# Attention sums of an eight-core transformer kernel, computed with the exponentials as the stationary operand

### What is the reference?

```python
# top-k: 8 query heads share one key and value head of 64; each query keeps 512 keys
s = jnp.einsum('bqhd,bqkd->bqhk', qb, ks).astype(f32) * scale
pr = jax.nn.softmax(jnp.where(valid, s, NEG_INF), axis=-1)
out_a = jnp.einsum('bqhk,bqkd->bqhd', pr.astype(vs.dtype), vs)
# differential: 4 heads, two softmaxes each, values of width 128, causal
a = probs(q1b, k1) - lam * probs(q2b, k2)
ob = jnp.einsum('bhqs,bshe->bqhe', a.astype(v.dtype), v)
ob = rms_norm(ob, subln, SUBLN_EPS) * (1.0 - lambda_init)
merged = jnp.concatenate([out_a, ob], axis=-1)
mix = merged @ w_out
```

### What does the change do?

The exponentials are now the stationary operand, in tiles of 128 keys by 128 queries, and the values with a column of ones behind them move: 129 columns in the differential attention, 65 in the top-k one. Sums come out with a query in each row, and their denominator in the last column. VectorE takes a reciprocal per row and scales; the differential attention's sum of squares is taken per row on ScalarE. TensorE then transposes the result back (four transposes a block) into a bank of the ring that is free, and ScalarE copies it out. The matrix of ones, the logarithms and exponentials at full width, and GpSimd's part in both attentions go. Values are stored with rows of 66 and 130 elements.

```diff
         for c in (2 * h, 2 * h + 1):
             n = 4 * c + 4
             segs.append(([("BE", c, hd, j) for j in range(n)], [("BV", c, hd, j) for j in range(n)],
-                         [(0, ("B1", c, hd)), (2, ("B2", c, hd)), (4, ("BQ", c, hd)), (5, ("B3", c, hd))]))
+                         [(0, ("B1", c, hd)), (2, ("BQ", c, hd)), (4, ("B3", c, hd)), (8, ("B4", c, hd))]))
     for g in paired(segs):
...
         segs.append(([("AE", i, j) for j in range(i + 1)], [("AV", i, j) for j in range(i + 1)],
-                     [(0, ("AF", i)), (1, ("AG", i)), (2, ("AH", i))]))
+                     [(0, ("AF", i)), (2, ("AH", i))]))
...
+    def aside(self):
+        return self.next("aside", [b for b in self.ring if self.held.get(b, ()) is not None])
...
+        def head_sum(qb, e):
+            if qb < 3:
+                return bank(6 + e)[:, 130 * qb:130 * qb + 129]
+            return bank(3)[:, 130 * e:130 * e + 129]
...
                     e_ = eX[e_buf(e_of(s))]
-                    for e in range(2):
-                        mm(bank(6 + e)[:, t0:512], vd[hd % 2][:, j, :], e_[:, e, 0:n], j == 0, j == 4 * c + 3)
-                    for e in range(2):
-                        g = mm(bank(3)[64 * e:64 * e + 64, t0:512], ones[:, 0:64], e_[:, e, 0:n], j == 0, j == 4 * c + 3)
+                    for qb in range(t0 // 128, 4):
+                        for e in range(2):
+                            opens = j == 0 and (qb == 0 or (qb == 3 and e == 0))
+                            closes = j == 4 * c + qb and (qb == 2 or (qb == 3 and e == 1))
+                            g = mm(head_sum(qb, e), e_[:, e, qb * 128 - t0:qb * 128 - t0 + 128], vd[hd % 2][:, j, 0:129],
+                                   opens, closes)
                     g.then_inc(sems["ev"], 1)
-                elif k == "B3":
+                elif k == "B4":
                     banks_free(s)
-                    pe.wait_ge("s2", V("m2", s))
-                    mm(bank(A.bank[s][0]), ones, sq2[:], True, True).then_inc(sems["m2"], 1)
+                    pe.wait_ge("b3n", V("b3n", ("B3",) + s[1:]))
+                    b = bank(A.bank[s][0]).bitcast(BF16)
+                    for qb in range(4):
+                        g = pe.op(eng.transpose(out=b[:, qb * 128:(qb + 1) * 128], in_=on[:, qb * 128:(qb + 1) * 128], identity=ident))
+                    g.then_inc(sems["m2"], 1)
...
                     for e in range(2):
-                        g = mm(bank(6 + e), VA[:, j, e * 64:e * 64 + 128], e_[:, e, :], j == 0, j == i)
+                        for a in range(4):
+                            g = mm(bank(6 + e)[:, 66 * a:66 * a + 65], e_[:, e, a * 128:(a + 1) * 128], VA[:, j, 0:65],
+                                   j == 0 and a == 0, j == i and a == 3)
                     g.then_inc(sems["ev"], 1)
+                elif k == "AH":
+                    n = V("ar", ("AF", s[1]))
+                    banks_free(s)
+                    pe.wait_ge("ar", n)
+                    b = bank(A.bank[s][0]).bitcast(BF16)
+                    for a in range(4):
+                        g = pe.op(eng.transpose(out=b[:, a * 128:(a + 1) * 128], in_=qo[n % 2][:, a * 128:(a + 1) * 128], identity=ident))
+                    g.then_inc(sems["qt"], 1)
...
-                elif k == "AF":
-                    n = V("axl", s)
-                    r = rd[n % 2]
-                    if n > 2:
-                        act.wait_ge("af", n - 2)
-                    act.wait_ge("b3", V("b3", ("B3", s[1] // 8 * 2 + 1, 3)))
-                    act.wait_ge("ev", N("ev", s))
-                    fn(r[0:64, :], bank(6)[64:128, :], AF.Ln)
-                    fn(r[64:128, :], bank(7)[0:64, :], AF.Ln).then_inc(sems["axl"], 1)
-                elif k == "AG":
-                    n = V("ax", s)
-                    act.wait_ge("axl", n)
-                    fn(rd[n % 2][:], rd[n % 2][:], AF.Exp, -1.0).then_inc(sems["ax"], 1)
-                elif k == "B1":
-                    n = V("bl", s)
-                    act.wait_ge("ev", N("ev", s))
-                    fn(dl[:], bank(3), AF.Ln).then_inc(sems["bl"], 1)
-                    act.wait_ge("bl", n)
-                    act.wait_ge("b1m", n - 1)
-                    fn(fa[2][0:64, :], dl[0:64, :], AF.Exp, -1.0)
-                    fn(fa[3][64:128, :], dl[64:128, :], AF.Exp, -1.0).then_inc(sems["bx"], 1)
+                elif k == "AH":
+                    q = (s[1] % 8) * 128
+                    act.wait_ge("qt", V("qt", s))
+                    fn(QA[s[1] // 8][:, :, q:q + 128], bank(A.bank[s][0]).bitcast(BF16)[:, 0:512].rearrange("p (a n) -> p a n", a=4),
+                       AF.Copy).then_inc(sems["af"], 1)
                 elif k == "BQ":
                     n = V("s2", s)
                     act.wait_ge("b1o", n)
-                    act.wait_ge("m2", n - 1)
-                    fn(sq2[:], ob[:], AF.Square, float(128.0 ** -0.5)).then_inc(sems["s2"], 1)
+                    act.wait_ge("b3l", n - 1)
+                    for qb in range(4):
+                        x = slice(qb * 128, (qb + 1) * 128)
+                        g = fn(sq2[:, x], ob[:, x], AF.Square, float(128.0 ** -0.5), accum_out=ss[:, qb:qb + 1])
+                    g.then_inc(sems["s2"], 1)
                 elif k == "B3":
+                    n = V("b3x", s)
+                    act.wait_ge("s2", n)
+                    act.wait_ge("b3n", n - 1)
+                    fn(rs4, ss, AF.Ln, bias=epsb[:, 1:2]).then_inc(sems["b3l"], 1)
+                    act.wait_ge("b3l", n)
+                    fn(rs4, rs4, AF.Exp, -0.5).then_inc(sems["b3x"], 1)
+                elif k == "B4":
                     n = V("b3", s)
+                    x, before = N("od", s)
                     act.wait_ge("m2", n)
-                    act.wait_ge("b3", n - 1)
-                    for name in ("ms0", "ms1"):
-                        act.wait_ge(name, N(name, s))
-                    fn(fb[:], bank(A.bank[s][0]), AF.Ln, bias=epsb[:, 1:2]).then_inc(sems["b3l"], 1)
-                    act.wait_ge("b3l", n)
-                    fn(fb[:], fb[:], AF.Exp, -0.5).then_inc(sems["b3x"], 1)
+                    act.wait_ge(f"bs{x}", before)
+                    fn(od[x][:], bank(A.bank[s][0]).bitcast(BF16)[:, 0:512], AF.Copy).then_inc(sems["b3"], 1)
...
+                    acc = pair2(6)[:, :, 0:264].rearrange("p e (a n) -> p e a n", a=4)
                     dve.wait_ge("ev", N("ev", s))
                     if n > 2:
-                        dve.wait_ge("af", n - 2)
-                    for e in range(2):
-                        p = slice(64 * e, 64 * e + 64)
-                        g = dve.op(eng.tensor_copy(out=ra[n % 2][p, :], in_=bank(6 + e)[p, :]))
-                    g.then_inc(sems["ar"], 1)
+                        dve.wait_ge("qt", n - 2)
+                    for name in ("ms0", "ms1"):
+                        dve.wait_ge(name, N(name, s))
+                    dve.op(eng.reciprocal(out=r, in_=acc[:, :, :, 64])).then_inc(sems["rk"], 1)
+                    dve.wait_ge("rk", n)
+                    tt(qo[n % 2][:].rearrange("p (a e n) -> p e a n", a=4, e=2), acc[:, :, :, 0:64],
+                       r.unsqueeze(3).to_broadcast([128, 2, 4, 64]), ALU.mult).then_inc(sems["ar"], 1)
                 elif k == "B1":
+                    n = V("b1", s)
+                    r = rc.rearrange("p (e q) -> p e q", e=2)
+                    near = pair2(6)[:, :, 0:390].rearrange("p e (q n) -> p e q n", q=3)
+                    last = bank(3)[:, 0:260].rearrange("p (e n) -> p e n", e=2)
+                    P = fa[:].rearrange("p e (q n) -> p e q n", q=4)
                     dve.wait_ge("ev", N("ev", s))
-                    dve.wait_ge("b1o", V("b1", s) - 1)
-                    dve.op(eng.tensor_copy(out=fa[0][:], in_=bank(6)))
-                    dve.op(eng.tensor_copy(out=fa[1][:], in_=bank(7))).then_inc(sems["b1"], 1)
-                elif k == "B2":
-                    n = V("b2", s)
-                    dve.wait_ge("by", n)
+                    dve.wait_ge("b1o", n - 1)
+                    dve.wait_ge("lam", 8)
+                    dve.op(eng.reciprocal(out=r[:, :, 0:3], in_=near[:, :, :, 128])).then_inc(sems["b1r"], 1)
+                    dve.op(eng.reciprocal(out=r[:, :, 3], in_=last[:, :, 128])).then_inc(sems["b1r"], 1)
+                    dve.wait_ge("b1r", 3 * n - 1)
+                    ts(rc[:, 4:8], rc[:, 4:8], neglam, ALU.mult).then_inc(sems["b1r"], 1)
+                    dve.wait_ge("b1r", 3 * n)
+                    tt(P[:, :, 0:3, :], near[:, :, :, 0:128], r[:, :, 0:3].unsqueeze(3).to_broadcast([128, 2, 3, 128]), ALU.mult)
+                    tt(P[:, :, 3, :], last[:, :, 0:128], r[:, :, 3:4].to_broadcast([128, 2, 128]), ALU.mult).then_inc(sems["b1"], 1)
                     dve.wait_ge("b1", n)
-                    tt(fa[0][:], fa[0][:], fa[2][:], ALU.mult)
-                    tt(fa[1][:], fa[1][:], fa[3][:], ALU.mult).then_inc(sems["b1m"], 1)
```

(115 more changed lines are left out.)

5 lines of the change are left out of this document (2 added, 3 removed).

### Where does the old version spend its time?

How to read it: one execution, slowest core, us unless ns; L and a number is a source line. 1 busy time by engine, 2 the same in 40 slices (tenths; PEclk the granted TensorE clock), 3 DMA queues, 4 the chain that set the end, 5 groups by cost and what they waited for, 6 DMA issues and landing times.

```text
span 3264.5 us, 40124 instructions; the slowest of 8 cores (3242.9 to 3264.5 us)
## 1 busy us (share of the span) xinstructions
PE 2997.9 (92%) x15216; PEld 1284.3 (39%) x15216; DVE 1718.2 (53%) x2567; ACT 1402.5 (43%) x1874; POOL 639.5 (20%) x844
## 2 busy tenths in 40 slices
PE   7999798988899979999789999989997999989996
PEld 2444333333334434433223444434443445534442
DVE  2215798349789968622378423651136314664115
ACT  2111365545466655566566314641110216753114
POOL 0011132111212241201110101350020101342014
PEclk9999899999999999999899999999998999999998
DMA  7568543458433434523544744545589644647432
GB/s 134 77 104 174 129 81 80 100 118 179 92 65 69 74 49 85 115 59 83 113 105 107 141 78 95 114 63 87 90 147 214 135 76 109 160 128 136 76 62 75
DMA packets 173054, 341.02 MB, mean 104 GB/s; under 512 B 63552, under 2 KB 83776, under 8 KB 172864
## 3 DMA queue, kind: packets, MB, share of 16 engines
q0 software_dynamic: 55456, 190.41, 36.5%
q1 hardware_dynamic: 117408, 148.06, 15.5%
HBM read 465.88 MB, written 62.91 MB: 162 GB/s over the span
## 4 chain that ended last, share of the span: by engine, by line
PE 69%; DVE 12%; ACT 7%; DMA 5%; issue 4%; POOL 2%; SPq 1%; DVEq 0%; POOLq 0%; ACTq 0%
PE pp L1166 69%; DVE hn L1577 3%; ACT eX L1417 2%; DVE t L1574 2%; DVE I L1577 2%; DVE mk L1582 1%; DMA vO<-vs 1%; DVE stg L1668 1%; DMA qk_s<-stg 1%; SPq L1922 1%; DMA rope<-rope 1%; DVE act L1574 1%; ACT eO L1417 1%; POOL h L1857 1%; ACT rdo L1417 1%
## 5 line engine op out<-in xcount | busy, mean ns | idle before, releaser
L1166 PE MATMUL pp<-hn,w 128*128 128x512 bf16 x7232 | 1641.5, 383 | 84.5 <-DVE hn L1577 34.2
L1166 PEld LDWEIGHTS pp<-hn,w 128*128 128x128 bf16 x7232 | 694.5, 98 | 974.5 <-issue 87.1
L1166 PE MATMUL pp<-act,w 128*128 128x512 bf16 x2816 | 673.2, 382 | 13.2 <-DVE act L1574 7.9
L1574 DVE TENSOR_TENSOR act<-sg,pp 128x512 bf16<-128x512 f32 x352 | 240.4, 685 | 656.9 <-PE pp L1166 633.6
L1417 ACT ACTIVATE sg<-pp 128x512 f32<-128x512 f32 x416 | 246.5, 595 | 729.4 <-PE pp L1166 723.6
L1166 PEld LDWEIGHTS pp<-act,w 128*128 128x128 bf16 x2816 | 250.6, 98 | 326.4 <-issue 58.8
L1417 ACT ACTIVATE eX<-pp 128x1024 bf16<-128x1024 f32 (+3 forms) x296 | 282.5, 954 | 218.6 <-PE pp L1166 217.0
L1417 ACT ACTIVATE sq<-h 128x1024 bf16<-128x1024 f32 x144 | 151.3, 1054 | 451.8 <-DVE h L1577 237.1
L1577 DVE SCALAR_TENSOR_TENSOR hn<-h,gsb,rstd 128x512 bf16<-128x512 f32 x256 | 212.7, 895 | 62.9 <-ACT rstd L1417 62.9
L1577 DVE SCALAR_TENSOR_TENSOR h<-pp,h 128x512 f32<-128x512 f32 x128 | 88.2, 689 | 224.6 <-PE pp L1166 223.3
L1577 DVE SCALAR_TENSOR_TENSOR I<-rb,WI,I 128x512 f32<-128x512 f32 (+3 forms) x280 | 191.7, 685 | 23.8 <-ACT rb L1417 16.3
(11 more groups left out here) (109 smaller groups left out, 2310.8 us busy)
## 6 DMA issues: line engine op xcount, KB each, us to landing
w<-ffn_a_wg POOLq DMA_DIRECT2D x44, 512.0 KB, 6.8
w<-ffn_a_wu POOLq DMA_DIRECT2D x44, 512.0 KB, 9.5
w<-ffn_b_wg POOLq DMA_DIRECT2D x44, 512.0 KB, 6.9
w<-ffn_b_wu POOLq DMA_DIRECT2D x44, 512.0 KB, 8.7
w<-ffn_a_wd POOLq DMA_DIRECT2D x32, 512.0 KB, 7.4
hs<-h SPq DMA_DIRECT2D x32, 512.0 KB, 4.6
h<-hs SPq DMA_DIRECT2D x32, 512.0 KB, 8.9
w<-ffn_b_wd POOLq DMA_DIRECT2D x32, 512.0 KB, 7.2
```

The costliest lines, as they stand in the source:

```text
L1166: return pe.op(eng.matmul(out, lhsT=lhsT, rhs=rhs, start=start, stop=stop))
L1574: return dve.op(eng.tensor_tensor(out=out, in0=a, in1=b, op=op))
```

### How fast was the old version?

| | |
|---|---|
| time, median of 3 runs (range) | 3277.79 us (3274.35 to 3278.05) |
| span of the profiled execution, slowest core | 3264.5 us |
| spans of the 8 cores | 3242.9 to 3264.5 us |
| busy: TensorE, VectorE, ScalarE, GpSimd | 2997.9 (92%), 1718.2 (53%), 1402.5 (43%), 639.5 us (20%) |
| chain that ended last: TensorE, VectorE, ScalarE, DMA, issue | 69%, 12%, 7%, 5%, 4% |
| first differential stretch, 570 to 740 us: TensorE, VectorE, ScalarE busy | 154.60, 74.56, 84.11 us |
| first top-k stretch, 740 to 880 us | 126.88, 128.44, 68.54 us |
| second top-k stretch, 1590 to 1810 us | 185.18, 157.68, 132.38 us |

### What was predicted before the run?

TensorE was taken as mostly the bound, VectorE only in the earlier top-k stretch. Of 65 us shed, 30, 7, 8 and 2 reach the end, minus 3 for block ends: about 44 us, so 3233 us, range 3208 to 3262.

### What happened to the run time?

Change in run time: -0.46%.

The kernel after takes 3253.20 us (median of 11 runs), the one before 3277.79 (median of 11); on the same chips the ratio is 0.9954 (95% interval 0.9933 to 0.9976). That is about 15 us gained, 8 to 22 with the interval, where 44 were forecast; the medians lie 24.6 us apart, but they mix disturbed runs, which the ratio leaves out. 3253 us lies inside the range of 3208 to 3262, but the gain is a third of the one forecast.

What follows compares the result with a forecast made beforehand.

Steps and rivals of the forecast that it cites:

- block ends: Both attentions: small reciprocals and broadcast products hold the sum banks some 1 us longer and transposes wait in order; minus 3 us.
- way to a slower kernel: Weight loads bind small matmuls; transposes wait for VectorE, 1 us and more at 32 ends, 0.2 per step: 3290 us; slower 0.05.
- differential step at full width: Differential attention: value and ones matmuls of 0.87 us become eight of 129 columns, 0.54 us; saves 0.33 in 112 steps, 37 us.
- top-k step: Top-k attention: two 512-column matmuls, 0.53 us, become eight of 65 columns, 0.33 us; saves 0.2 in 136 steps, 27 us.
- diagonal step: Differential attention's diagonal steps: an estimated saving of 0.1 us in each of 48, 5 us.
- Later differential stretch: Second differential attention, TensorE busy 182.60 of 190 us: 30 of 33 us saved reach the end.
- Earlier differential stretch: First differential attention, TensorE busy 154.60 of 170 us: 7 of 9 us saved reach the end.
- Earlier top-k stretch: First top-k attention, VectorE ahead of TensorE at 128.44 of 140 us: 2 of 7 us saved reach the end.
- Later top-k stretch: Second top-k attention, where exponential and mask multiply already end waits: 8 of 20 us saved reach the end.
- not the bound: Both attentions: ScalarE and GpSimd lose full-width logarithms, exponentials, copies and products, but did not bound the kernel; no gain counted.

Runs made afterwards that it cites:

- short products: Kernel with value rows padded to 288 and 640 bytes, its two broadcast products at differential block ends cut to 2 columns per 128: 3218.84 us, ratio 0.9850 to before.

### Why was the prediction wrong?

**The main cause of the measured outcome.** The change gained only about 15 us (ratio 0.9954) because it also made the stored rows of the values crooked: 260 bytes at multiples of 260, and 528 bytes. With nothing changed but these rows padded to 288 and 640 bytes, both multiples of 32, the same kernel took 3229.76 us, 23 us less. With only 260 bytes of each 288 stored, it was at 0.9946 of before again. And the kernel before, with nothing changed but its rows of 256 bytes stored at multiples of 260, lost 0.7% (0.2 to 1.2). In the first projection, on the slowest core, these stores hold SyncE's queue for 33 us instead of 11, and the stores of the projection's own rows behind them come late; on other cores the queue is held less and the row stores land late instead. On all eight VectorE waits 18.2 to 22.9 us to get a staging tile back (7.3 at most before). On the slowest core TensorE then waits 14.12 us and runs for a while at a lower granted clock (0.66 on the mean of 20 us, 1.00 before); the first projection ends 18 us late, and in the second, which runs beside the first top-k stretch, some 5 us more are lost (that stretch took 6.9 us longer than before, and 2.2 longer with whole rows). How the crooked rows slow the DMA engines is not shown: the records of the single packets account for only some 2 us of the 18, by estimate.

**The step that failed** is the list of terms. The prediction went through matmuls, transposes, block ends and the other engines' work, and took the widening of the value rows from 128 to 130 and from 192 to 66 elements for nothing. Its sum of 44 us lacks a term of 23 us against; 44 less 23 are 21, and 15 (8 to 22) were measured. Its way to a slower kernel (small matmuls bound by weight loads, transposes waiting in order) did not hold this either, and the 3290 us that it gave is not the sum of its own terms: 32 us for 32 block ends and 59 for 0.2 us in 296 steps make 3325 with the forecast's 3234. With whole rows, the changed kernel took 3229.76 us, close to the 3233 forecast.

**Prices of the matmuls: near, and their errors cancel in part.** The prediction took 0.54 us for eight matmuls of 128 columns from the odd attention, and 0.33 for eight of 65 from matmuls of 72 columns at 41 ns. The traces after have 0.55 to 0.59 us (median 0.59) and 0.34 to 0.38 (median 0.37). So a differential step at full width saves 0.28 us and not 0.33, about 31 us in 112 steps where 37 were counted; a top-k step saves 0.15 and not 0.2, 21 us in 136 steps where 27 were counted. A diagonal step saves 0.22 us on the mean of its three widths where 0.1 was estimated, 11 us in 48 steps and not 5. The prediction also split the differential saving by stretch as 33 and 9 us; its own prices give 31 and 10 (88 and 24 full steps, 24 diagonal ones in each).

**How much of it reaches the end: the sum held by luck, its parts did not.** With the stored rows padded to whole multiples of 32 bytes:

- Later differential stretch: 30 us forecast, 21 measured (by the prices just given TensorE shed an estimated 30 us of matmuls there). TensorE was busy for 182.60 of 190 us there before, and the prediction let nearly all of the saving through. But with less to do, TensorE arrives early at the scores, whose banks ScalarE is still reading: its waits for the exponential rose from 3.3 to 13.3 us in the stretch, on every core. ScalarE's share of two thirds of the stretch did not show that it would be next in line. That these waits are the shortfall is argued from their size; no run changed the exponential.
- Earlier differential stretch: 7 forecast, 1.6 measured. Blocks of 4 and 8 key tiles end often, and at each end VectorE takes two reciprocals, a small product and two broadcast products, 1.84 us in all, before the sum banks are free. The prediction allowed 3 us for all 32 block ends; TensorE waited 9.6 us for these products in this stretch alone, where it had waited 2.5 for the copies in their place before. With the two products cut to a few columns, the stretch gained 8.3 us instead of 1.6.
- Earlier top-k stretch: 2 forecast, 2 lost, from the end of the differential stretch to the end of this one. TensorE's transposes stand in its order and wait for VectorE, which is full of the projection's rotary products. Of TensorE's waits, 682 to 860 us (total, times, longest), this line is that of the transposes; together with the other matmuls TensorE waited 15.3 us for these products, where it had waited 6.8 before the change:

```profile
PE pp L1385 <- DVE t L1590: 11.0, 6, 4.2
```

- Later top-k stretch: 8 forecast, 15 gained. TensorE's waits for the exponentials fell there from 24.8 to 12.2 us on the slowest core, before and then with whole rows:

```profile
PE pp L1166 <- ACT eX L1417: 24.8, 29, 9.0
```

```profile
PE pp L1178 <- ACT eX L1444: 12.2, 22, 1.2
```

  But most of the fall is one wait of 9.0 us, and it did not come from the attention. ScalarE, which also copies the odd layer's values (vos) for storing, stood still for a store of theirs in the kernel before:

```profile
1629.42 0.66 ACT L1417 ACTIVATE vos<-pp 128x256 bf16<-128x256 f32 x2 [8.51 <-DMA vs<-vos]
```

  It stood so for 8.0 to 12.6 us on six of the eight cores before the change, on one of eight after it (8.2 us), and on none with whole rows (2.1 at most). The two cores that were spared before took 207 us for the stretch, the six others 214 to 218; with whole rows the median is 196. So about 7 of the 15 us come from a wait that the prediction did not know and that falls on some cores and not on others (with the short products it was back on four, 6.4 to 10.3 us); why it went is not shown. The rest, some 11 us on a spared core, is near the 8 forecast. ScalarE is also rid of two logarithms and a full-width exponential for each block, which the prediction had set down as "not the bound"; no run tried that alone.

The overshoots and shortfalls cancelled by luck, so that 41.7 us, gained by the last product of the last feed-forward (median of the cores), meet the 44 forecast. The parts were missed by up to 9 us each.

### What carries over to other kernels?

When a change gives a tensor a column more, look at where its rows are stored: keep starts and ends of stored rows at multiples of 32 bytes, even if the padding costs a tenth more bytes, as it did here. A store that nobody waits for is not off the path if it shares a queue or the DMA engines with stores whose tiles are needed soon. And where TensorE is 96% busy, ask who is second before crediting the whole saving: here the two differential stretches fell 14 us short of 37. The hold on the sum banks at block ends, shown by a run, had the larger part in the earlier one; the waits for the exponentials, read from the traces alone, in the later one. And look at the longest single wait before crediting a fall of a total: one store explained most of it in the later top-k stretch.

### What did the runs show of the hardware?

- Crooked rows. A packet stored to DRAM took 19.6 ns for 256 bytes at multiples of 256, 23.7 ns for 288 at multiples of 288, and 54.0 ns for 260 at multiples of 260. Most of that is a tail: the median one took 19 to 31 ns by core, against 18, but a tenth took over 102 to 184 ns. In the first projection the means were 21, 23 and 36 ns. Loads back are mixed into the counts of the other two kernels, so their means (29.0 and 31.5 ns) are not comparable. The Trainium skill, "Collectives: The Full Stack", section "Rules for kernel authors", asks for buffers of a collective aligned to 32 bytes, which "Prevents HW read-modify-write"; the runs agree in that 32 bytes were enough (288 is no multiple of 64), though they don't show the mechanism, and smaller multiples weren't tried. The Trainium skill, "DMA: Bandwidth & Descriptors", section "Specifications", says that below 512 bytes a DMA does read-modify-write; whole rows of 256 and 288 bytes went at 20 to 24 ns here, while crooked pieces of 528 bytes took 130 ns and whole ones of 640 bytes 46, so in this case the edges counted more than that size.
- Slow packets slow their neighbours: with the 260 bytes stored in slots of 288, the aligned packets of 640 bytes on the same queue took 106 ns instead of 46, by the mean; their median was the same (45 and 46 ns).
- A DMA's issue can hold its queue: in the changed kernel one instruction stood 19.69 us on SyncE's queue on the slowest core, while the four stores ahead of it took 20.6 to 39.4 us to land. On another core the same instruction took 0.68 us, and the row stores behind it were then as late in landing. So the hold alone doesn't tell how late the work behind it will be.
